# Feed-forward parts in the order 4, 3, 3, 4, 4, 4 in place of 4, 4, 4, 4, 3, 3

**Profiler page.** One profiled execution on the slowest core, in us unless ns is written; L12 is line 12 of the kernel. 1 busy time (PEld: TensorE's weight loads), 2 busy tenths in 40 slices (PEclk: granted clock), 3 DMA queues, 4 the chain that ended last, 5 costly groups with the idle time before them and its releaser, 6 DMA issues.

```text
span 1449.4 us, 25675 instructions
## 1 busy us (share of the span) xinstructions
PE 1424.2 (98%) x10212; PEld 1373.0 (95%) x10212; DVE 1015.0 (70%) x1739; ACT 663.0 (46%) x1186; POOL 69.8 (5%) x121
## 2 busy tenths in 40 slices
PE   7999999999999999999999999999999999999997
PEld 6899999999999899999789999998999999999997
DVE  5667677676776776667886667557767686867766
ACT  5543525253435444576825453226525253534354
POOL 3000000000000130000100000003000000000001
PEclk9999999999999999999999999999999999999999
DMA  9762534444344612232362222444324232331221
GB/s 306 211 197 61 160 102 146 117 146 146 110 138 132 183 35 68 73 93 58 101 178 78 76 62 75 131 145 126 94 59 146 59 88 88 88 88 52 85 68 73
DMA packets 218956, 161.02 MB, mean 111 GB/s; under 512 B 6762, under 2 KB 204582, under 8 KB 218850
## 3 DMA queue, kind: packets, MB, share of 16 engines
q1 hardware_dynamic: 216450, 153.87, 35.6%
q0 software_dynamic: 1696, 5.56, 1.3%
q10 hardware_dynamic: 704, 0.12, 0.0%
HBM read 151.50 MB, written 8.03 MB: 110 GB/s over the span
## 4 chain that ended last, share of the span: by engine, by line
PE 94%; DVE 4%; ACT 1%; issue 0%; DMA 0%; POOL 0%; DVEq 0%; SPq 0%; ACTq 0%
PE acc L843 24%; PE pC L1066 19%; PE acc L1171 18%; PE acc L1066 14%; PE acc L1054 4%; PE acc L1124 2%; PE pB L966 2%; PE acc L1035 1%; PE pC L1311 1%; PE pB L925 1%; PE pB L1296 1%; PE pC L1446 1%; PE pC L1330 1%; PE acc L860 0%; PE pC L985 0%
## 5 line engine op out<-in xcount | busy, mean ns | idle before, releaser
L1540 ACT ACTIVATE slot<-raw 128x512 fp32r<-128x512 f32 (+1 forms) x310 | 189.6, 616 | 235.3 <-PE acc L1171 139.0
L2115 DVE TENSOR_TENSOR slot<-raw,slot 128x512 fp32r<-128x512 f32 (+1 forms) x310 | 208.5, 676 | 53.2 <-ACT slot L1540 50.5
L1171 PE MATMUL acc<-hid_hi,slot 128*128 128x320 f32 x1240 | 238.7, 310 | 1.3 <-DVE xT L2053 1.3
L1066 PE MATMUL pC<-hn_hi,slot 128*128 128x320 f32 x912 | 216.3, 309 | 0.0
L1171 PEld LDWEIGHTS acc<-hid_hi,slot 128*128 128x128 f32 x1240 | 195.1, 188 | 4.4 <-issue 3.6
L843 PE MATMUL acc<-hn_hi,whi 128*128 128x320 f32 x672 | 161.0, 321 | 0.0
L1066 PEld LDWEIGHTS pC<-hn_hi,slot 128*128 128x128 f32 x912 | 156.2, 188 | 2.5 <-issue 2.5
L843 PE MATMUL acc<-hn_hi,wlo 128*128 128x320 f32 x672 | 153.1, 309 | 0.0
L843 PE MATMUL acc<-hn_lo,whi 128*128 128x320 f32 x672 | 152.8, 309 | 0.0
L1066 PE MATMUL acc<-tT,slot 128*128 128x320 f32 x912 | 146.3, 309 | 0.0
L1171 PE MATMUL acc<-hid_lo,slot 128*128 128x320 f32 x620 | 142.0, 308 | 0.0
(11 more groups left out here) (386 smaller groups left out, 2414.5 us busy)
## 6 DMA issues: line engine op xcount, KB each, us to landing
raw<-in_ffn_w SPq DMA_DIRECT2D x88, 512.0 KB, 5.2
sraw<-in_w_ada SPq DMA_DIRECT2D x26, 1024.0 KB, 6.7
wraw<-in_w_in SPq DMA_DIRECT2D x36, 512.0 KB, 3.8
raw<-in_ffn_w SPq DMA_DIRECT2D x16, 1024.0 KB, 5.1
ada_raw<-in_w_ada SPq DMA_DIRECT2D x8, 1024.0 KB, 11.7
wraw<-in_w_out SPq DMA_DIRECT2D x16, 512.0 KB, 4.1
raw<-in_ffn_w SPq DMA_DIRECT2D x8, 768.0 KB, 4.4
sraw<-in_w_ada_final SPq DMA_DIRECT2D x6, 1024.0 KB, 7.7
```

The lines of the kernel that those rows point to most:

```text
L1066: last = mm(out, w[:, kk * P:(kk + 1) * P], a, start=(first and kk == 0 and t == 0), stop=(kk == KQ - 1 and t == 2), skip_group_check=not ...
L1171: last = mm(a[h], w[t // 2][:, k, :], (hid_hi, hid_lo)[t % 2][:, k * TOK + h * HALF:k * TOK + (h + 1) * HALF], start=(k == 0 and t == 0), ...
L1540: A(slot_as(fi, b, 0), source_of(fi, b), ACT.Copy).then_inc(blk_hi, 1)
L2115: V.tensor_tensor(out=slot_as(fi, b, 1), in0=source_of(fi, b), in1=slot_as(fi, b, 0).bitcast(F32), op=ALU.subtract).then_inc(blk_lo, 1)
```

**Starting point.**

- time, median of 3 runs: 1453.26 us (1451.44 to 1456.31)
- profiled execution: 1451.06 us, span 1449.4 us
- PE (TensorE matmul) busy: 1424.2 us, 98%
- DVE (VectorE) busy: 1015.0 us, 70%
- ACT (ScalarE) busy: 663.0 us, 46%
- share of the chain that ended last: PE 94%, DVE 4%, ACT 1%
- read from memory: 151.50 MB, 110 GB/s over the span
- mean granted clock of TensorE: 0.999 of full

**Task.**

```python
def swiglu(h, w1, w2):
    g, u = jnp.split(h @ w1, 2, axis=-1)          # w1: 1024 x 5632, so g and u have 2816 columns
    return (jax.nn.silu(g) * u) @ w2               # w2: 2816 x 1024
...
        x = x + 0.5 * g1[:, None, :] * swiglu(hn, ffn_w1[l, 0], ffn_w2[l, 0])
        ...                                        # the mixer
        hn = modulate(rmsnorm(x, norm_g[l, 2]), sh3, sc3)
        x = x + 0.5 * g3[:, None, :] * swiglu(hn, ffn_w1[l, 1], ffn_w2[l, 1])
...
    y = modulate(rmsnorm(x, final_norm_g), shf, scf)
```

**Modification.** The 22 inner tiles are cut into parts of 4, 3, 3, 4, 4 and 4 instead of 4, 4, 4, 4, 3 and 3, in both feed-forwards. The number of parts, pairs and matmuls in the downs is the same. The last part has four tiles, so that each of its output tiles has 24 matmuls instead of 18. The places at which finished tiles are turned to rows are set anew: `TURNS[d] = {j: f}` turns tile f before matmul j of output tile d, and `z_row` copies it out.

```diff
-PARTS = (4, 4, 4, 4, 3, 3)
-PART0 = (0, 4, 8, 12, 16, 19)
+PARTS = (4, 3, 3, 4, 4, 4)
+PART0 = (0, 4, 7, 10, 14, 18)
...
-        TURNS = {3: {12: 0}, 4: {12: 1}, 5: {6: 2}, 6: {0: 3, 12: 4}, 7: {9: 5}}
+        TURNS = {3: {0: 0, 12: 1}, 4: {6: 2}, 5: {6: 3}, 6: {6: 4}, 7: {6: 5}}
...
-                        for n in {3: (0,), 4: (1,), 5: (2, 3), 6: (4,), 7: (5,)}[d]:
+                        for n in {3: (0, 1), 4: (2,), 5: (3,), 6: (4,), 7: (5,)}[d]:
                             z_row(n)
```

**Outcome.** Run time stayed within half a per cent, up by 0.25%.

| | before | after |
|---|---|---|
| time, median of 7 runs each | 1453.1 us (1451.44 to 1456.31) | 1456.24 us (1455.33 to 1457.83) |
| ratio, with 95% interval | | 1.0025 (1.0016 to 1.0034) |
| profiled span | 1449.4 us | 1454.9 us |
| PE busy | 1424.2 us | 1427.1 us |

The change makes the kernel about 3.6 us slower by the ratio, which is that of the means of the runs; the medians differ by 3.1 us. A second comparison of the same pair of kernels on one chip gave 1.0027 (1.0017 to 1.0037).

The account below looks back on a forecast made before the run. The prediction took TensorE to bound the kernel in both feed-forwards, so only its waits could move. Its terms, +1.3 + 1.0 - 0.5, about +1.8 us, gave 1455.0 us, with a range of 1451.5 to 1458.5.

Parts of the forecast that it names:

- TensorE bounds, only its waits can move: Both feed-forwards: TensorE is busy 33.74 of 35 us and 30.50 of 31 us, matmuls stay the same, only its waits change.
- The 1.3 us wait for a bank comes twice: Second feed-forward, downs of inner three-tile parts: TensorE's wait for an accumulator from VectorE may come twice, not once, +1.3 us.
- The first feed-forward loses about 1 us at the boundary that has no duo any more: First feed-forward, part two of three tiles: two output tiles interleave, the third waits for its bank, about +1.0 us.
- The longer last part loses its 0.5 us wait: Last part: with 3.5 us per output tile instead of 2.6, a turn's wait for the previous turn's copy goes, -0.5 us.
- The strongest way to the other side: Ends of both feed-forwards: long last parts relieve VectorE and ScalarE, the 1.3 us wait doesn't come back, time 1451.5 us.

**Why the prediction held within its range, and where its terms were wrong.**

The forecast was 1455.0 us, 1451.5 to 1458.5, as 1.8 us over before from three terms; the time is 1456.24 us, 3.6 us or 0.25% over before (ratio 1.0025, 1.0016 to 1.0034). The direction and the kind of cost were right, but the rise is twice the forecast one. It held because the range is wide against its terms, and one of them had the wrong sign.

**The main cause.** The two parts of three tiles, moved inward, stand where VectorE and the boundaries have no room, and TensorE, busy for 98% of the time, waits there. A boundary is the place between a part's last pair and its downs, and a duo is the block of conditioning columns that fills the gap there. Three costs and one gain, each from the trace, and the costs by an experiment too (the second one in part): +1.3 to +1.9 us in the first feed-forward, where two boundaries lost their duo, +1.5 us for the second inner part of three tiles in the second one, +0.7 us in the last part, -0.7 us at the end of the first feed-forward. Sum: +2.8 to +3.4 us, for 3.6 measured. With the duos of the first feed-forward moved back to the boundaries and one copy of the last part put earlier, the kernel took 1453.38 us, 0.9998 of before; with VectorE's weight sums in the two inner parts cut as well (work left out), 0.9988.

**"TensorE bounds, only its waits can move": right.** Instructions are the same on every engine; with the duos moved, the copy earlier and the sums cut, all in one kernel, the second feed-forward falls from 445.8 to 442.2 us.

**"The 1.3 us wait for a bank comes twice": right in size and count, half told in its cause.** The downs of an inner part of three tiles take 22.76 us for 21.24 us of matmuls, before once and after twice. The prediction put it on the close ends of the interleaved tiles. The trace shows the rest: the wait is not that of the output tile next to them but of the sixth, which needs the bank of the fourth; VectorE gets its first tile only 5.5 us into the downs, and then has the adds and the weight sums of the next pair in one row. With two sums of 0.69 us cut to 0.19 each, both downs took 1.0 us less. A part of three tiles with a duo at its boundary has the same sums and no wait, as VectorE gets the first tile there after 3.0 us; so the late end of the interleaved tiles, which the prediction named, is needed as well. The prediction also didn't see that the second feed-forward's boundary behind pair 6 has no duo, while the one behind pair 7 that it replaces had one; no run tests what that costs. The PSUM — Partial Sum Buffer page of the Trainium skill, section "Engine vs sequencer instructions", says "ScalarE/VectorE/GpSimdE queues are strict FIFO"; this trace agrees: the add at 1190.93 us, whose accumulator was complete before TensorE went on at 1188.10, ran behind the two sums. So did ScalarE's copy of the tile turned at 1417.48: it ran at 1420.50, behind a square for which ScalarE stood idle for 1.99 us.

**"The first feed-forward loses about 1 us at the boundary that has no duo any more": right mechanism, too small.** It is 1.6 us (371.14 to 372.71), and 1.3 to 1.9 in the three other profiles with the duos unmoved, as not one but two boundaries lost their duo: that of the second part (three tiles, behind pair 6) and that of the fifth (four tiles, behind pair 17). At both TensorE waits for the low part of the last hidden tile, and at the first also 0.4 us for a bank. The prediction costed the first only. There its 1.0 us was met (22.26 us for 21.24 us of matmuls), in part by luck: the bank wait that it named is less than half of it by the trace. With duos behind pairs 6 and 17 the stretch took 371.15 us, as before.

**"The longer last part loses its 0.5 us wait": wrong, and of the wrong sign.** This is the wait of a turn of a finished tile to rows for ScalarE's copy of the turn before. The last part got 0.9 us more of that wait (1.4 us), and 0.7 us longer in sum. The prediction looked at the time that an output tile gives, 3.5 instead of 2.6 us, and not at the new places of the turns: the first two stand in one output tile, 12 matmuls (1.8 us) apart, and between them ScalarE must copy the first, which in its order stood behind a square that waited for VectorE. That is 1.2 us of error out of the 1.8 us by which the sum fell short. With the copy one place earlier the last part took 31.59 instead of 33.18 us, and the kernel 1454.98 us, 1.0009 of before.

**What the prediction had no term for: -0.7 us.** At the end of the first feed-forward a wait of 0.7 us for the reciprocal root (rcol) is gone in every kernel whose last part has four tiles. The trace has it in all seven profiles of such kernels (494.31 to 494.36 us between the feed-forwards for 495.07, where the clock was full); no run isolates why. With the errors of the terms (0.2, 0.6 and 1.2 us too little) it makes 1.3 of the 1.8 us by which the sum fell short.

**The strongest way to the other side**, that the 1.3 us wait doesn't come back and the time is 1451.5 us, did not come about: it came back, twice.

**What stays open.** The stretches of the profiles sum to +2.8 to +3.4 us, and the runs say +3.6 and +3.9 (ratios 1.0025 and 1.0027); the intervals hold the sums. Counted in the same way, the kernels with the duos moved, the copy earlier, the sums cut, duos and copy, and all three should lie +1.5, +1.2, +0.9, -0.1 and -2.1 us from before; their ratios say +0.9, +1.3, +0.7, -0.3 and -1.7. The first four were not run beside the changed kernel, so their distance to its 1.0025 (2.3 to 2.9 us for a single edit) isn't their gain; that is the 1.6, 1.6 and 2.0 us of the stretches.

The rest of the 3.6 to 3.9 us may lie in TensorE's clock. Where both kernels were run on one chip, all nine runs of the changed kernel list a mean granted clock of 0.997 or 0.998, and ten of the 19 of before list 0.999. At equal clock the changed kernel takes 2.8 us more (1455.56 for 1452.72 at 0.998) and 3.1 us more (1456.95 for 1453.85 at 0.997), as the stretches say. Whether it meets the lower clock more often by its own doing or by chance, no run shows. The first down of the first feed-forward, alike in all programs, takes 28.3 us in some profiles and up to 29.7 in others. The three longest (29.4 to 29.7) are among the four profiles with the duos unmoved, but the fourth of these has 28.3; whether it is slower in the changed kernel on average can't be told from so few.

**What to carry to other kernels.**

When one engine is busy for 98% of the time, a reordering changes nothing but waits: list, for each boundary, what fills the gap until the last input is ready, and see what the new order takes out of it; here two lost fillers cost 1.3 to 1.9 us, and putting them back cost nothing. A turn or hand-over between two engines is as early as the first instruction ahead of it in the other's order, not as early as that engine is idle: look what the consumer's order has before it. And give the vector engine's spare work a place where its deadline isn't near: averages (70% busy) hide a stretch of 17 us without a gap of note (from 1185.66 us on, the longest is 0.04 us).

**What the runs showed of the hardware.**

In four of the eight profiles, one of them of the changed kernel, the granted clock of TensorE falls to its lower level of 1.2 GHz for a short time, soon after TensorE had been partly idle (10.94 of 13 us busy). The changed kernel, by stretches:

```profile
511.00:524.00 13.00, 13.00 (x91) 12.79 (x90) 9.40 (x11) 5.92 (x9) 9.69 (x16) 1.00 0.00 0
524.00:537.00 13.00, 10.94 (x74) 10.41 (x73) 10.03 (x21) 5.74 (x14) 0.00 (x0) 1.00 0.30 82
537.00:550.00 13.00, 12.86 (x80) 12.64 (x81) 8.00 (x17) 5.75 (x14) 0.00 (x0) 0.87 0.15 42
```

The same kernel once more, with the same idle time in 520 to 540 us and a clock of 1.00 throughout:

```profile
520.00:540.00 20.00, 17.79 (x122) 17.19 (x121) 14.34 (x31) 10.78 (x23) 2.63 (x6) 1.00 0.20 54
540.00:560.00 20.00, 20.00 (x142) 19.77 (x141) 11.99 (x20) 7.33 (x16) 0.00 (x0) 1.00 0.20 53
```

It costs 1.5 to 1.6 us (495.83 to 495.92 us between the feed-forwards for 494.31 to 494.36), nearly half of what the change costs, and it comes and goes for one program. The 5.5 us between the two first profiles (1454.9 less 1449.4) are so not all the effect of the change: 1.6 us are this, and 0.9 us lie ahead of the first down, where the two programs are alike. That section of the program must be set apart before two profiles are subtracted. The page TensorE: Matmul & The Clock Gate of the Trainium skill, section "What's actually happening", says that the clock is set by how busy TensorE has been recently; the trace agrees as to where it falls, and shows that the same idle time doesn't always bring it.
